# Hybrid decoder block on eight cores: an early tanh table load, a rearranged final norm, another first bank for the out projection

### Which function is being tuned?

```python
h = rms_norm(x, g_mix) * (1 + sc1) + sh1          # sh*, sc*, ga* from silu(c) @ w_ada + b_ada
z = h @ w_in + b_in
q, k, v, conv_b, conv_c, conv_x, gate_a, gate_c = split(z)
attn = sliding_window_sink_attention(q, k, v, sinks)
conv = conv_b * causal_depthwise_conv(conv_c * conv_x, conv_w)
merged = sigmoid(gate_a) * attn + sigmoid(gate_c) * conv
x = x + ga1 * (merged @ w_out)
h = rms_norm(x, g_ffn) * (1 + sc2) + sh2
g, u = split(h @ w_ffn_in)
x = x + ga2 * ((silu(g) * u) @ w_ffn_out)
return rms_norm(x, g_final)
```

### What does the change do?

A tanh of one element that nothing reads is added on ScalarE behind the input's last row scaling. In the final norm of the two half tiles, the diagonal is built in blocks of 128 columns instead of by one VectorE operation: both blocks on ScalarE for the first half, one on each engine for the second. The scheduler's latency of 1.5 us ahead of the first half's broadcast matmul is gone. For the second half, five matmuls into bank 5, which nothing reads, are put behind the last column sums. The out projection's rotation begins with banks 4 and 5 instead of 0 and 1.

```diff
-        def rstd_short(srcs, n, sd, b, late):
+        def rstd_short(srcs, n, sd, b, early):
...
+            mark = []
...
-                P.op("pe", [lambda e, m=m, t=t, a=a, i=i: e.matmul(bank(b)[:, i:i + 1], lhsT=t[a + i * 128, a + (i + 1) * 128],
+                mark.append(P.op("pe", [lambda e, m=m, t=t, a=a, i=i: e.matmul(bank(b)[:, i:i + 1], lhsT=t[a + i * 128, a + (i + 1) * 128],
...
-            P.op("dve", lambda e: e.tensor_tensor(out=d[o + 512, o + 512 + n].rearrange("p (i t) -> p i t", i=nk),
-                                                  in0=IDENT.t[:].rearrange("p (o t) -> p o t", o=1).to_broadcast([128, nk, 128]),
-                                                  in1=d[o + 8, o + 8 + nk].rearrange("p (i o) -> p i o", o=1).to_broadcast([128, nk, 128]),
-                                                  op=ALU.mult),
-                 reads=[IDENT.iv(), d.iv(o + 8, o + 8 + nk)], writes=[d.iv(o + 512, o + 512 + n)], cost=0.1 + n / 900)
+            for i in range(nk):
+                io = dict(reads=[IDENT.iv(), d.iv(o + 8, o + 8 + nk)], writes=[d.iv(o + 512 + i * 128, o + 640 + i * 128)], cost=0.25)
+                if early or i % 2:
+                    P.op("act", lambda e, i=i: e.activation(out=d[o + 512 + i * 128, o + 640 + i * 128], in_=IDENT.t[:], func=AF.Copy,
+                                                            scale=d[o + 8 + i, o + 9 + i]), **io)
+                else:
+                    P.op("dve", lambda e, i=i: e.tensor_scalar(out=d[o + 512 + i * 128, o + 640 + i * 128], in0=IDENT.t[:],
+                                                               scalar1=d[o + 8 + i, o + 9 + i], scalar2=None, op0=ALU.mult), **io)
+            if not early:
+
+                P.op("pe", [lambda e: e.matmul(bank(5), lhsT=FO[0, 128], rhs=FO[0, 512], start=True, stop=True) for _ in range(5)],
+                     reads=[FO.iv(0, 512)], writes=[pv_(5)], cost=1.1, after=(mark[-1],))
             P.op("pe", [lambda e: e.matmul(bank(b)[:, 0:n], lhsT=ONESF.t[:], rhs=d[o + 512, o + 512 + n], start=True, stop=True)],
-                 reads=[ONESF.iv(), d.iv(o + 512, o + 512 + n)], writes=[pv_(b)], cost=4 * n / 2400 + 0.1, lat=late)
+                 reads=[ONESF.iv(), d.iv(o + 512, o + 512 + n)], writes=[pv_(b)], cost=4 * n / 2400 + 0.1)
...
         scale(X, 4096, 4, 5, XN1, ("dve", "act", "dve", "act"))
+
+
+        P.op("act", lambda e: e.activation(out=RSTD[19, 20], in_=EPSC.t[:], func=AF.Tanh), reads=[EPSC.iv()], writes=[RSTD.iv(19, 20)], cost=1.5,
+             after=(P.last["act"],))
...
-                rstd_short([(ACC, (i % 2) * 512)] + list(more), n, (RS, ro), sb, 0.0 if len(on_dve) == 8 else 1.5)
+                rstd_short([(ACC, (i % 2) * 512)] + list(more), n, (RS, ro), sb, len(on_dve) < 8)
...
-        banks[:] = [0, 1, 2, 3, 4, 5]
+        banks[:] = [4, 5, 0, 1, 2, 3]
```

More of the change, by code:

```diff
@@ L487, in rstd_short @@
             for m, (t, a) in enumerate(srcs):
-                P.op("pe", [lambda e, m=m, t=t, a=a, i=i: e.matmul(bank(b)[:, i:i + 1], lhsT=t[a + i * 128, a + (i + 1) * 128],
+                mark.append(P.op("pe", [lambda e, m=m, t=t, a=a, i=i: e.matmul(bank(b)[:, i:i + 1], lhsT=t[a + i * 128, a + (i + 1) * 128],
                                                                    rhs=ONESF.t[:, 0:1], start=(m == 0 and i == 0),
                                                                    stop=(m == last and i == nk - 1), skip_group_check=True) for i in range(nk)],
-                     reads=[ONESF.iv(), t.iv(a, a + n)], writes=[pv_(b)], cost=0.25 * nk)
+                     reads=[ONESF.iv(), t.iv(a, a + n)], writes=[pv_(b)], cost=0.25 * nk))
             P.op("act", lambda e: e.activation(out=d[o, o + nk], in_=bank(b)[:, 0:nk], func=AF.Sqrt, bias=EPSC.t[:], scale=1.0 / D),
```

### What did one profiled run look like?

The page is one execution under the profiler, slowest core; times in us unless marked ns, Lnnn a source line. Parts: engine busy times, 40 slices in busy tenths (PEclk is TensorE's granted clock), DMA queues, the critical chain, the costliest instruction groups (busy, mean ns, idle before and its releaser), DMA issues.

```text
span 1028.1 us, 15592 instructions; the slowest of 8 cores (1024.6 to 1028.1 us)
## 1 busy us (share of the span) xinstructions
PE 966.2 (94%) x5598; PEld 454.7 (44%) x5598; DVE 574.9 (56%) x844; ACT 387.8 (38%) x599; POOL 214.7 (21%) x282
## 2 busy tenths in 40 slices
PE   0499999999999999999999999999999999999995
PEld 0444444444444444444444444444444444444444
DVE  0347859596968786878978621244121243353654
ACT  3366545554545454545367611100111100233233
POOL 3000323232221212122665210000100001123214
PEclk9999999999999999999999999999999999999997
DMA  9980473755462634032902252200522202110222
GB/s 202 189 217 1 65 120 40 108 83 72 75 109 93 138 108 69 5 58 32 144 12 41 42 82 41 41 1 1 93 42 41 41 1 43 29 54 30 83 82 83
DMA packets 44651, 72.26 MB, mean 70 GB/s; under 512 B 19600, under 2 KB 21904, under 8 KB 42528
## 3 DMA queue, kind: packets, MB, share of 16 engines
q0 software_dynamic: 21600, 45.36, 28.5%
q1 hardware_dynamic: 22976, 25.91, 8.2%
HBM read 108.15 MB, written 8.45 MB: 113 GB/s over the span
## 4 chain that ended last, share of the span: by engine, by line
PE 74%; DVE 13%; DMA 4%; issue 4%; ACT 3%; POOL 1%; DVEq 0%; ACTq 0%; POOLq 0%
PE psum L1001 29%; PE psum L613 21%; PE psum L1017 14%; DVE rden L790 5%; PE psum L943 4%; DMA wadaB<-w_ada_l 4%; PE psum L765 2%; DVE cv L688 2%; DVE pT L753 2%; PE psum L741 1%; DVE nrm L791 1%; ACT cv L685 1%; DVE u L676 1%; DVE xres L1049 1%; PE psum L472 1%
## 5 line engine op out<-in xcount | busy, mean ns | idle before, releaser
L613 PE MATMUL psum<-h,ws 128*128 128x512 bf16 (+1 forms) x1744 | 365.8, 363 | 4.2 <-DVE cv L696 2.0
L1001 PE MATMUL psum<-h,fws 128*128 128x512 bf16 x1408 | 305.9, 379 | 0.0
L613 PEld LDWEIGHTS psum<-h,ws 128*128 128x128 bf16 x1744 | 162.0, 98 | 181.2 <-issue 24.6
L1001 PEld LDWEIGHTS psum<-h,fws 128*128 128x128 bf16 x1408 | 137.8, 98 | 167.8 <-issue 2.9
L1009 ACT ACTIVATE sg<-psum 128x512 bf16<-128x512 f32 (+1 forms) x89 | 52.4, 591 | 308.8 <-PE psum L1001 308.7
L1011 DVE TENSOR_TENSOR mg<-psum,sg 128x512 bf16<-128x512 f32 (+1 forms) x89 | 60.8, 684 | 192.3 <-PE psum L1001 187.9
L1017 PE MATMUL psum<-mg,fwo 128*128 128x512 bf16 (+1 forms) x760 | 153.2, 363 | 0.7 <-DVE mg L1011 0.7
L804 POOL TENSOR_TENSOR mg<-nrm,cv 128x256 bf16<-128x256 f32 x64 | 61.0, 952 | 290.9 <-DVE nrm L793 175.0
L790 DVE RECIPROCAL rden<-rden 128x256 f32<-128x256 f32 x64 | 111.7, 1746 | 12.8 <-ACT rden L788 12.4
L1024 DVE SCALAR_TENSOR_TENSOR xres<-psum,modc,xres 128x512 f32<-128x512 f32 (+1 forms) x104 | 73.5, 709 | 76.8 <-PE psum L1017 76.8
L1017 PEld LDWEIGHTS psum<-mg,fwo 128*128 128x128 bf16 x760 | 74.3, 98 | 78.9 <-issue 1.2
(11 more groups left out here) (102 smaller groups left out, 700.2 us busy)
## 6 DMA issues: line engine op xcount, KB each, us to landing
ws<-w_in_l POOLq DMA_DIRECT2D x50, 256.0 KB, 6.1
fws<-w_fi_l POOLq DMA_DIRECT2D x44, 256.0 KB, 4.7
wadaB<-w_ada_l POOLq DMA_DIRECT2D x20, 512.0 KB, 7.2
xres<-xtok SPq DMA_DIRECT2D x8, 1024.0 KB, 10.8
xres<-xt SPq DMA_DIRECT2D x8, 1024.0 KB, 6.3
out<-xres SPq DMA_DIRECT2D x12, 512.0 KB, 3.4
fwo<-w_fo_l POOLq DMA_DIRECT2D x22, 256.0 KB, 7.0
wadaA<-w_ada_l POOLq DMA_DIRECT2D x4, 512.0 KB, 22.5
```

The source lines that it names most:

```text
L613: P.op("pe", [lambda e, k=k: e.matmul(bank(b)[:, 0:n], lhsT=WS[s * 1024 + k * 128, s * 1024 + (k + 1) * 128], rhs=hk(k, col, n), start=(k ...
L1001: P.op("pe", [lambda e, k=k, w=w, wo=wo, b=b: e.matmul(bank(b), lhsT=w[wo + k * 128, wo + (k + 1) * 128], rhs=hk(k, 128 + tt * 512, 512), ...
```

### How fast was the old version?

| what | value |
|---|---|
| time, median of 3 (lowest to highest) | 1028.96 us (1028.56 to 1029.44) |
| profiled execution: time; span of its slowest core | 1029.82 us; 1028.1 us |
| busy: PE, DVE, ACT, POOL | 966.2, 574.9, 387.8, 214.7 us |
| PE's idle time ahead of the out projection's matmuls (L943), in all | 0.8 us |
| granted TensorE clock from 1010 to 1016, 1016 to 1018, 1018 to 1020 us | 1.00, 0.87, 0.50 |

### Did it help?

New time over old: 0.9977, so close to no change.

The changed kernel takes 0.9977 of the time before (95% interval 0.997 to 0.9985): its median is 1027.05 us beside 1029.27 us for the kernel before in the same comparison. That is 2.2 us less by the medians and 2.4 us less by the ratio, and the interval reaches from 1.5 to 3.1 us. All ratios here are of executions in which no die ran at a lower clock. The profiled execution took 1027.14 us, with a span of 1025.4 us on its slowest core, core 0. The first products start up to 3 us apart on the cores (49.5 to 52.6 us after the change; on core 0 TensorE waits 3.2 us for a transfer of weights ahead of them), so stages are compared here by their lengths, as the mean of eight cores read from the traces.

The account below looks back on a forecast made before the run. TensorE, busy for 966 of 1028.1 us, was taken as the bound, so only its waits and the serial end could be saved. 1.3 + 0.5 + 0.3 + 0.3 = 2.4 us, from 1028.96 to about 1026.5 us, within 1024.6 to 1028.6.

Parts of the forecast that it names:

- What ends the program: Behind TensorE's last large product: only the serial end there can be saved; other engines' scaling and the stores behind it stay.
- The first half's broadcast runs earlier: Final norm: with its diagonal on ScalarE and no added latency, it should leave the second half's sums; 0.5 us.
- The second half's diagonal split over two engines: Final norm: the diagonal, 0.67 us on VectorE, shared between two engines; 0.3 us.
- The unread products: Before the last broadcast: they fill TensorE's 1.67 us wait, so it needs 0.68 rather than 0.98 us; 0.3 us.
- The first tanh: Behind the last row scaling: its table load falls into ScalarE's idle time; TensorE's gain, about 1.3 us, should reach the end.
- strongest way to no gain: Tanh's 1.3 us lost to later waits, and ScalarE's queued diagonals holding TensorE up at the end; leaves 1028.6 us.
- eaten up by the next transfer: After the early tanh: the 1.3 us lost to a transfer or VectorE result that TensorE then meets early.
- Later loads at this place stay: Table loads after the first tanh's: they remain because the square roots come between; no gain claimed.
- The banks, nothing: Out projection: its products wait 0.8 us in all, but nothing is counted for the changed banks.

### Why the total was right and its terms were not

The forecast was 2.4 us less, 1.3 from the early tanh and 1.1 from the end of the program, with nothing from the banks. Measured is a ratio of 0.9977, about 2.4 us, and the median of 1027.05 us lies in the stated range. Direction and size hold, but the size by luck: the end gave 1.8 us, more than its terms and by another path, and the tanh only some 0.3 to 0.6.

The main cause of the gain is that GpSimd's last work starts 1.6 us sooner, and that this work, the scaling of the first half of the last tile, with the drain behind it, ends the program: the first half's changes alone took 1.64 us off the end, of 1.82 in all.

- **What ends the program: wrong.** The prediction took the second half's chain, from its sums to its stores, as the end. The end is GpSimd's drain, the entry that closes its queue: it lasts until 8.1 us behind GpSimd's last operation, and SyncE, through with the stores, stood there for 3.3 us before the change (slowest core). From the start of the last output product (its last matmul) to the end it was 15.7 us on every core before and is 13.9 after. With the first half's changes alone it was 14.05 us, with the second half's alone 15.5, and with two of GpSimd's six scalings moved to VectorE in the changed kernel 12.6, at 0.9962 of the time before. The stores, too, were done 1.3 us sooner after the change (11.6 instead of 12.9 us behind that start), but the time between them and the end ranged from 2.3 to 3.4 us over the cores before, while the end followed GpSimd's drain by 0.23 us on every core.
- **The first half's broadcast runs earlier, worth 0.5 us: right event, wrong path, too small.** The prediction valued it as a gap that closes in the second half's sums on TensorE. These did run without the broadcast between them, but that is off the path. What counts is that GpSimd's scaling begins 1.4 instead of 3.1 us behind the start of the last output product. Leaving out the scheduler's latency of 1.5 us alone brought 1.5 us, since the broadcast then stands ahead of all the second half's sums in TensorE's queue, the first of which wait for GpSimd's accumulation, instead of behind half of them. The diagonal on ScalarE added 0.1.
- **The second half's diagonal split over two engines, 0.3 us: did not come about.** VectorE's block of 128 columns took 0.73 us where 256 columns had taken 0.67. It would have been off the path in any case.
- **The unread products, to keep TensorE's clock up for the last broadcast, 0.3 us: a shorter broadcast came on most cores, the gain did not.** The broadcast took 0.67 us on six of eight cores after, with a granted clock of 1.00 in it, the upper level of 2.4 GHz; on the other two it took 1.19 us at 0.50 (1.2 GHz). Before, it took 0.98 to 1.19 us on seven of eight; on the slowest core the clock fell from 1.00 to 0.50 at that place. The mean fell from 1.07 to 0.80 us, so the step was rightly sized, but it is off the path. The second half's two changes together shortened the end by 0.18 us, and that is GpSimd's: its six scalings took 4.14 instead of 4.32 us.
- **The first tanh, 1.3 us: right at the place, wrong in "should reach the end".** Over the three kernels traced with it the first scores came 1.27 us earlier than over the four without it, but the out projection began only 0.3 us earlier (0.6 between the kernels before and after, with over 2 us between cores). ScalarE and VectorE then wait for the input rows of the third and fourth tile, 3.6 instead of 0.8 us a core, and the cores that wait least keep 0.9 us of the gain, while those that wait over 5 us lose all of it. The prediction named "eaten up by the next transfer" as a part of its strongest way to no gain and gave it too little weight: the arrival of those rows was not read. That these waits are the cause is supported by this comparison of cores; no run moved the loads.
- **Later loads at this place stay: right.** The square roots still bring two more pairs of loads until 85.3 us (core 0 after). Between the early load and the first tanh there is none, though ScalarE evicts with another function, identity. The Trainium skill, "ScalarE: Activation LUTs", section "Table sets: the hidden batching unit", says that cheap functions such as copy and identity lie in every set; the trace agrees, with tanh at 59.92 us and no load since 38.15.
- **The banks, nothing: right as far as the traces show.** From the out projection's first product to the start of the last output product it is 521.4 us in both; the banks were not changed alone.

### What carries over to other kernels?

Find out which engine's queue ends last before pricing the end of a kernel: the chain of busy instructions led to VectorE's last scaling here, while the rows of the closing line showed GpSimd's drain. An engine whose last operation is early can still be the one that ends the program; here moving two of its operations to another engine brought 1.3 us more, until the stores ended last on three cores. A wait saved in front of work that hangs on transfers is worth only the time until the next of them lands, so look at how much slack those transfers have.

### What did the runs show of the hardware?

- GpSimd's drain at the end ended 8.09 us behind its last operation on all eight cores of all seven kernels, with six scalings in front of it or four. The drains of VectorE, ScalarE and TensorE ended 0.03 to 0.06 us behind theirs; SyncE's took 7 to 13 ns. What GpSimd does in that time the traces do not show: it may be the drain itself, or work that ends later than GpSimd's rows say.
- VectorE and GpSimd slow one another here. The 128x256 diagonal with two inputs took 0.42 to 0.46 us where about half of it fell into the gap between two of GpSimd's accumulations, and 0.67 to 1.00 us beside the scaling on 31 of 32 cores (0.49 on one). In each of these 32 cases one of GpSimd's scalings was stretched from 0.72 to 0.90 us or more; in the three kernels without this diagonal beside the scaling none was. The Trainium skill, "SBUF — State Buffer", section "Who interferes with whom", says that a VectorE instruction with two SBUF inputs contends with a GpSimd instruction that reads SBUF; the trace agrees. The one-input block of 128 columns took 0.47 to 0.48, 0.67 to 0.68 and 0.73 to 0.75 us beside the scaling, in three kernels; why it varies was not tested.
- Five unread products of 512 columns ahead of the last broadcast did not keep TensorE's clock up every time: with them the broadcast took 0.67 us on 15 of 24 cores (three kernels), without them 0.67 to 0.71 us on 3 of 32 (four kernels), and 0.87 to 1.19 us on the others. On the slowest core before, the granted clock was 1.00 until TensorE's wait of 1.67 us and 0.63 in the broadcast behind it. On core 2 after, it was 1.00 from 1012.00 to 1014.60 us, a stretch that holds the unread products and a wait of 0.53 us, and 0.50 in the broadcast behind it.
